# A hybrid decoder block on eight cores: HGRN level low parts on VectorE, and four steps set later in the order

## The edit

The low part of each HGRN level, `pair(l, 1)`, is subtracted on VectorE, right behind the level's exponent step, and no longer on GpSimd. Four positions in the order move: the halo read of HGRN head 2 (and, with it, the turn of head 3) from part 14 to part 17; the second, third and fourth stick-breaking steps from parts 4, 6, 9 to 5, 8, 10; and differential attention's first step from part 4 to part 24 of its work list, whose other steps are scaled to end, as before, 24 parts ahead of the list's end.

```diff
     run(parts_of(*[("V", (SB, g, i)) for g in range(2) for i in range(NT)]),
-        [(3, ("hg_state", 2)), (14, ("hg_halo", 2)), (14, ("hg_turn", 3))] + levels[:1]
+        [(3, ("hg_state", 2)), (17, ("hg_halo", 2)), (17, ("hg_turn", 3))] + levels[:1]
         + [(27, ("hg_state", 3))] + levels[1:3] + [(37, ("hg_halo", 3))] + levels[3:])
     for u in range(1, 4):
         run(parts_of(("K", (SB, u, 0)), ("Q", (SB, u)), ("K", (SB, u, 1))),
-            [(at, ("sb", NT * (u - 1) + j)) for j, at in enumerate((2, 4, 6, 9, 15, 18, 20, 22))])
+            [(at, ("sb", NT * (u - 1) + j)) for j, at in enumerate((2, 5, 8, 10, 16, 18, 20, 22) if u == 1 else (2, 4, 6, 9, 15, 18, 20, 22))])
...
-    run(work, [(4 + sum(gap for gap, _ in da[:i]) * (len(work) - DA_REST) // length, step) for i, (_, step) in enumerate(da)])
+    run(work, [(DA_FIRST + sum(gap for gap, _ in da[:i]) * (len(work) - DA_FIRST - DA_REST) // length, step) for i, (_, step) in enumerate(da)])
...
-DA_REST = 24
+DA_FIRST, DA_REST = 24, 24
...
-                elif kind == "hg_prep":
-                    l = args[0]
-                    pool.wait_ge(s["lev_hi"], l + 1)
-                    pool.tensor_tensor(flat(pair(l, 1)), xslot(l), f32(flat(pair(l, 0))),
-                                       ALU.subtract).then_inc(s["lev_lo"], 1)
...
                 elif kind == "hg_prep":
-                    exponent(args[0])
+                    l = args[0]
+                    exponent(l)
+                    dve.wait_ge(s["lev_hi"], l + 1)
+                    dve.tensor_tensor(flat(pair(l, 1)), xslot(l), f32(flat(pair(l, 0))), ALU.subtract).then_inc(s["lev_lo"], 1)
```

## The computation

```
# A: HGRN2, 4 heads of 128
state = exp(last) * state + einsum('bhsk,bhsv->bhkv', kc * exp(last - cum), vc)
scores = einsum('bhtk,bhtsk,bhsk->bhts', qc, exp(rel), kc)       # rel = cum_t - cum_s, causal
o = einsum('bhtk,bhkv->bhtv', qc * exp(cum), state) + einsum('bhts,bhsv->bhtv', scores, vc)
# B: stick-breaking attention, 8 heads of 64
log_1mb = where(mask, log_sigmoid(-z), 0.0)
later = cumsum(log_1mb, reverse=True) - log_1mb
w = where(mask, exp(log_sigmoid(z) + later), 0.0)
# C: differential attention, 4 heads, two maps each, with a relative bias
p = softmax(where(dist >= 0, q @ k.T * DA_DH ** -0.5 + bias, -inf))
w = p[:, :, 0] - lam_full * p[:, :, 1]
# merge and MLP
x = x + (g_a * y_a + g_b * y_b + g_c * y_c) @ w_out
x = x + conv_glu_ffn(rmsnorm(x), w_up, conv_w, conv_b, w_down)
```

## Baseline

| | |
|---|---|
| median of 3 runs | 672.69 us (671.07 to 672.74) |
| the profiled execution | 671.15 us, span 669.2 us on its slowest core |
| spans of the 8 cores | 661.3 to 669.2 us |
| TensorE busy | 615.1 us, 92% of the span |
| VectorE, ScalarE, GpSimd busy | 44%, 35%, 35% |
| chain that ended last | TensorE 81%, VectorE 10%, ScalarE 3%, DMA 2%, issue 2%, GpSimd 1% |
| TensorE matmul 128x512 of a projection (line 393) | 0.40 us, overlapping its neighbours |

### Profiler output for the unedited kernel

How to read it: one execution, slowest core, us unless ns; L and a number is a source line. 1 busy time by engine, 2 the same in 40 slices (tenths; PEclk the granted TensorE clock), 3 DMA queues, 4 the chain that set the end, 5 groups by cost and what they waited for, 6 DMA issues and landing times.

```text
span 669.2 us, 11143 instructions; the slowest of 8 cores (661.3 to 669.2 us)
## 1 busy us (share of the span) xinstructions
PE 615.1 (92%) x4378; PEld 565.6 (85%) x4378; DVE 296.1 (44%) x652; ACT 235.0 (35%) x515; POOL 235.9 (35%) x228
## 2 busy tenths in 40 slices
PE   0378999999997998999999999899999999999995
PEld 0368898788897987888999988789999999999993
DVE  5887411555455316677761111235443324333333
ACT  3334203433332315566551111113244124444443
POOL 2753432422036055766754210041200131445442
PEclk9989999999998998999999999999999999999998
DMA  8255116311001013012002033497769999998000
GB/s 245 91 142 207 32 65 208 138 34 45 18 1 64 1 67 127 32 33 65 32 1 64 6 120 126 103 291 239 224 201 317 334 329 340 335 323 315 1 1 31
DMA packets 25731, 89.50 MB, mean 134 GB/s; under 512 B 2968, under 2 KB 3992, under 8 KB 25680
## 3 DMA queue, kind: packets, MB, share of 16 engines
q1 hardware_dynamic: 25680, 88.80, 41.0%
HBM read 88.24 MB, written 0.54 MB: 133 GB/s over the span
## 4 chain that ended last, share of the span: by engine, by line
PE 81%; DVE 10%; ACT 3%; DMA 2%; issue 2%; POOL 1%; SPq 0%; DVEq 0%; ACTq 0%; POOLq 0%
PE ps L1470 26%; PE ps L393 16%; PE ps L395 16%; PE ps L394 16%; DVE xr L1363 4%; DMA da_lg<-in_flip 1%; PE ps L1558 1%; PE ps L1568 1%; PE ps L1704 1%; DMA xr<-in_x 1%; DVE W L1110 1%; DVE sb_e L1294 1%; POOL W L731 1%; DVE hT L1370 1%; PE ps L1714 1%
## 5 line engine op out<-in xcount | busy, mean ns | idle before, releaser
L393 PE MATMUL ps<-W,hT 128*128 128x256 f32 x384 | 113.4, 295 | 23.0 <-DVE hT L1370 23.0
L394 PE MATMUL ps<-W,hT 128*128 128x256 f32 x384 | 110.5, 288 | 0.0
L395 PE MATMUL ps<-W,hT 128*128 128x256 f32 x384 | 110.4, 288 | 0.0
L393 PEld LDWEIGHTS ps<-W,hT 128*128 128x128 f32 x384 | 75.1, 196 | 25.2 <-issue 24.8
L393 PE MATMUL ps<-hT,W 128*128 128x512 f32 x192 | 77.6, 404 | 0.0
L395 PE MATMUL ps<-hT,W 128*128 128x512 f32 x192 | 76.6, 399 | 0.0
L394 PE MATMUL ps<-hT,W 128*128 128x512 f32 x192 | 76.5, 398 | 0.0
L394 PEld LDWEIGHTS ps<-W,hT 128*128 128x128 f32 x384 | 74.9, 195 | 0.4 <-issue 0.2
L395 PEld LDWEIGHTS ps<-W,hT 128*128 128x128 f32 x384 | 74.7, 195 | 0.0
L721 POOL TENSOR_SCALAR W<-raw 128x1024 fp32r<-128x1024 f32 x22 | 23.8, 1082 | 122.7 <-PE ps L395 103.3
L1470 PEld LDWEIGHTS ps<-h_own,raw 128*128 128x128 f32 x480 | 56.3, 191 | 3.3 <-issue 2.7
(11 more groups left out here) (303 smaller groups left out, 1330.3 us busy)
## 6 DMA issues: line engine op xcount, KB each, us to landing
raw<-in_weights SPq DMA_DIRECT2D x82, 512.0 KB, 8.7
raw_w<-in_weights SPq DMA_DIRECT2D x35, 512.0 KB, 10.4
raw_k<-in_weights SPq DMA_DIRECT2D x23, 512.0 KB, 13.0
xr<-in_x SPq DMA_DIRECT2D x8, 512.0 KB, 6.0
raw_a<-in_weights SPq DMA_DIRECT2D x8, 512.0 KB, 13.4
da_bias<-bias_rows SPq DMA_DIRECT2D x4, 448.0 KB, 8.9
raw_v<-in_weights SPq DMA_DIRECT2D x2, 512.0 KB, 13.6
sb_mask_raw<-in_sb_masks SPq DMA_DIRECT2D x1, 580.0 KB, 5.8
```

Of the source, the lines that this page charges most:

```text
L393: eng.matmul(out, a_hi, b_hi, start=start, stop=False, skip_group_check=True)
L394: eng.matmul(out, a_hi, b_lo, start=False, stop=False, skip_group_check=True)
L395: return eng.matmul(out, a_lo, b_hi, start=False, stop=stop, skip_group_check=True)
```

## Timing with the edit

The edit saved 0.88% of the run time.

The kernel took 666.41 us (median of 4 runs, 665.38 to 666.8) against 672.53 us before: the ratio is 0.9912, with a 95% interval of 0.9890 to 0.9933, so it is 6.1 us or 0.9% faster. In some runs the cores of one die ran at a lower clock and took longer; all times and ratios here are of the other runs.

A forecast was written before the change was run, and what follows sets the result against it. TensorE, busy 92% of the span, was taken to set the time. Gains 2.7 + 0.7 + 1.2 + 2.0 + 2.8 - 1.2 made 8.2 us, less 1.7 for reappearing waits: 666.2 us, range 662.5 to 670.5.

The forecast's parts named there:

- the low parts: HGRN levels: TensorE no longer waits for GpSimd's two weight splits; of 3.4 us, 0.7 comes back at the last level, 2.7 gained.
- the stick-breaking steps: Third stick-breaking step, moved by two K parts: about 1 us of its 2.1 us wait stays, 1.2 us gained.
- differential attention: Start 20 gate parts later covers the 2.8 us flip-matrix wait; closer steps over four heads cost 1.2 us of new waits.
- waits that reappear: Whole kernel: 1.7 us taken off the 8.2 us sum for waits that come back elsewhere.
- The state read: HGRN state read set three steps later: 0.7 us gained of a 0.8 us wait.
- The clock: HGRN levels and start of stick-breaking: granted clock no longer falls to 0.89, giving back 2 of 3.2 us.
- The other side: Slower, about 676 us, if VectorE beside GpSimd's splits evacuates banks late and closer attention steps wait; slower had chance 0.05.

## Looking back

### Why the time fell by 6 us, and why the low parts had little share in it

The forecast was 666.2 us and the kernel took 666.4. The sum was right and its terms were not: the low parts (2.7 us) and the stick-breaking steps (1.2 us) were too large, differential attention (1.6 us) too small, and 1.7 us had been taken off for waits that reappear, a figure with no row behind it. That these made up for each other is luck.

The main cause of the gain is the later start of differential attention. Put into the kernel before alone, it gave a ratio of 0.9956 (0.9940 to 0.9971), 3 of the 6 us. The low parts alone gave 0.9984 (0.9966 to 1.0001), and the state read with the stick-breaking steps 0.9984 (0.9971 to 0.9996). The three add to 0.76%; the whole change gave 0.88% (0.67 to 1.10), which is the same within the intervals.

**Differential attention.** The forecast took the 2.8 us wait for the flip matrix, less 1.2 us for steps that stand closer together: 1.6 us. Both sizes were about right (the wait is gone on every core; the transposes wait 1.2 us in place of 0.2 for VectorE). The step that failed is that it stopped at the wait. On a core with a 2.4 us wait the granted clock of the 5 us in which the wait ended was 0.74, eight projection records took 1.72 us where a core at full clock took 0.90, and the way on to the first transposes was about 1.5 us longer. Cores differed: two had no wait at all; on one of them the 64 KB of the flip matrix landed in 5.7 us, on two that waited in 9.07 and 9.5. From stick-breaking to the end they took 338.6 to 345.4 us before, and 339.6 to 341.5 us with the later start alone. The fastest core even lost 1 us; the time is that of the slowest, and it gained.

**The low parts on VectorE.** The forecast was 2.7 us and the clock behind it. The trace after shows TensorE waiting 3.3 us on the slowest core and 1.7 to 3.3 us (median 2.2) on the eight, where all had waited 3.4, and the clock of that stretch still at 0.89. With the low parts alone moved, the stretch from the last transpose of HGRN head 3 to the first masked stick-breaking matmul fell from 78.65 to 77.9 us in the median of the cores, so about 0.75 us came of the 2.7. The step that failed is "VectorE, where TensorE no longer waits for GpSimd": the forecast saw that a multiply beside GpSimd's split took 2.61 us, but charged it 0.7 us. In VectorE's order the low part now stands ahead of the masked copy of the scores, for which TensorE waits as well. The wait changed its name: with the low parts alone moved it was still 2.1 to 3.7 us (median 3.3), and only with the whole change did it lose about a third of its length on the median core. That the splits on GpSimd are the root of what is left was shown by holding back the two of them that fall into the levels until the levels' matmuls are done: TensorE's waits fell from 1.7 to 3.3 us to 0.3 or 0.4 on all eight cores, the same stretch from 77.1 us, its median in the kernel after, to 72.9, and the kernel, otherwise as after the change, had a ratio of 0.9837 (0.9818 to 0.9856) to the kernel before. Moving the low parts did not remove the cause; it took GpSimd's levels work out of the queue behind the splits and left VectorE's beside them. What holding the splits back would have been worth without the move was not measured.

The Trainium skill says why in "SBUF — State Buffer", section "SBUF: two separate sides": VectorE and GpSimd share a pair of ports as an exclusive lock, held for a whole instruction; among VectorE's operations that need it are those with two inputs in that memory, against a GpSimd operation that reads it. The trace agrees: the two-input multiply took 2.61 us in place of 0.42 and ended 0.3 us behind GpSimd's subtraction, while the masked copy, which reads the scores from the accumulators' banks and only its mask from that memory, took 0.72 us beside a split as it did elsewhere.

**The state read.** For the later halo read of HGRN head 2, for which TensorE needs that head's state, 0.7 us was forecast. With it and the stick-breaking steps moved alone, its 0.8 us wait is gone on every core, and the stretch around it, from the first HGRN transpose to the first masked stick-breaking matmul, fell by 0.55 us in the median. That term was about right.

**Stick-breaking.** 1.2 us was forecast, and 1 us was to stay. With these steps and the state read alone, the wait at the third step fell from 0.8 to 2.1 us to at most 0.3 us, but the step behind it, moved by one part only, waited 1.2 to 1.7 us, where most cores had 0.5 or 0.6, and the whole stretch took 73.1 us against 73.0. The step that failed is that the wait would go and not pass to the next step; the term was about nothing. What it may still do is spare a core the slow clock: 75.4 us on one of eight cores before, 73.5 at most with these steps alone. That is not shown, since the long form is rare. Two cores of the kernel after took 74.3 us at a full clock: they waited 2.6 us there, the others 1.1 to 1.8.

**The clock.** 2.0 us were counted for it behind the levels and at the start of stick-breaking. Behind the levels the slowest core got nothing back (0.89 before and after), and the clock fell there on all eight cores before and after. At the start of stick-breaking it had fallen on one core of eight before, the one whose rows the forecast read. What came, came behind the flip matrix, where none was counted: there three of eight cores had lost clock before, and none after.

**The other side.** 676 us were to come if VectorE, starved beside the splits, kept TensorE waiting through the levels. The mechanism was there, but it cost no more than the wait that it replaced (1.7 to 3.3 us against 3.4).

### What to carry to other kernels

Before work is moved off an engine because another waits behind it there, ask what else that engine's operations stop: here two splits on GpSimd held up VectorE as well, and the move mostly renamed the wait, while holding the splits back, on top of the move, gave 4.2 us in that stretch. A wait is worth its length and what the clock loses behind it, core by core; with a time set by the slowest of eight, a wait that only some cores have is worth more than its median. A step that is set later needs the steps behind it set later too, or the wait goes to them.

### What the runs showed of the hardware that was not expected

The length of one wait does not tell whether the granted clock falls behind it. Behind a wait of 2.8 us for the flip matrix one core stayed at 1.00, and another had 0.74 in the 5 us in which a wait of 2.4 us ended. After two waits of 1.66 and 1.65 us, some 6 us apart, the clock of the next 5 us was 0.66. Nor does it take two: with the whole change core 4 had a single wait of 1.7 us at the levels, and 0.72 and 0.60 in the 5 us around it and the next 5, while with the low parts moved alone two cores waited three times there, 3.7 us in all, and stayed at 1.00. These are means of a stretch in which the clock is at one or the other of its levels, 1.2 and 2.4 GHz.

A transfer of 64 KB that was issued right behind larger ones took 5.7 to 9.5 us to land, on different cores of one run.
